# Three pairs of split-weight buffers instead of four, and three raw weight buffers instead of two

**Profile.** The page is one execution under the profiler, slowest core; times in us unless marked ns, Lnnn a source line. Parts: engine busy times, 40 slices in busy tenths (PEclk is TensorE's granted clock), DMA queues, the critical chain, the costliest instruction groups (busy, mean ns, idle before and its releaser), DMA issues.

```text
span 1372.6 us, 21266 instructions
## 1 busy us (share of the span) xinstructions
PE 1359.2 (99%) x8272; PEld 1345.0 (98%) x8272; DVE 934.4 (68%) x1642; ACT 686.5 (50%) x992; POOL 197.3 (14%) x200
## 2 busy tenths in 40 slices
PE   9999999999999999999999999999999999999997
PEld 7999999999999999999999999999999999999997
DVE  7999655668985456789744567887445589964443
ACT  7565444355664444566633445665333556653332
POOL 2003021110031211001212110012220200130001
PEclk9999999999999999999999999999999999999999
DMA  6544533247535333464363335653532366534337
GB/s 211 143 127 124 207 124 118 98 129 208 134 109 210 120 123 108 130 193 137 108 222 109 122 108 147 177 149 124 191 122 96 137 174 201 178 108 173 117 99 95
DMA packets 140259, 195.91 MB, mean 143 GB/s; under 512 B 83712, under 2 KB 100480, under 8 KB 138496
## 3 DMA queue, kind: packets, MB, share of 16 engines
q1 hardware_dynamic: 140160, 194.56, 46.4%
HBM read 174.91 MB, written 19.61 MB: 142 GB/s over the span
## 4 chain that ended last, share of the span: by engine, by line
PE 90%; DVE 6%; DMA 1%; issue 1%; ACT 1%; SPq 1%; DVEq 0%; ACTq 0%
PE Z L519 28%; PE Z L521 28%; PE Z L520 28%; DVE wlo L1031 1%; DMA wraw<-w_all 1%; PE B L668 1%; PE B L658 1%; PE B L575 1%; DVE xres L1430 1%; PE B L552 0%; DVE snew L1191 0%; DMA ktm<-k_blocks 0%; DVE h_b L1071 0%; PE B L519 0%; PE B L521 0%
## 5 line engine op out<-in xcount | busy, mean ns | idle before, releaser
L1031 DVE TENSOR_TENSOR wlo<-wraw,whi 128x1024 fp32r<-128x1024 f32 x280 | 366.8, 1310 | 299.5 <-ACT whi L796 299.3
L519 PE MATMUL Z<-hhi,whi 128*128 128x416 f32 x1576 | 554.3, 352 | 0.0
L520 PE MATMUL Z<-hlo,whi 128*128 128x416 f32 x1576 | 549.4, 349 | 0.0
L521 PE MATMUL Z<-hhi,wlo 128*128 128x416 f32 x1576 | 549.4, 349 | 0.0
L796 ACT ACTIVATE whi<-wraw 128x1024 fp32r<-128x1024 f32 x280 | 295.6, 1057 | 442.2 <-PE Z L521 390.7
L519 PEld LDWEIGHTS Z<-hhi,whi 128*128 128x128 f32 x1576 | 295.9, 188 | 1.6 <-issue 0.6
L520 PEld LDWEIGHTS Z<-hlo,whi 128*128 128x128 f32 x1576 | 296.0, 188 | 0.5
L521 PEld LDWEIGHTS Z<-hhi,wlo 128*128 128x128 f32 x1576 | 295.8, 188 | 0.2
L521 PE MATMUL Z<-mhi,wlo 128*128 128x416 f32 x320 | 112.3, 351 | 0.0
L520 PE MATMUL Z<-mlo,whi 128*128 128x416 f32 x320 | 111.9, 350 | 0.0
L519 PE MATMUL Z<-mhi,whi 128*128 128x416 f32 x320 | 111.5, 348 | 0.0
(11 more groups left out here) (252 smaller groups left out, 1558.5 us busy)
## 6 DMA issues: line engine op xcount, KB each, us to landing
wraw<-w_all SPq DMA_DIRECT2D x280, 512.0 KB, 3.5
xres<-xT SPq DMA_DIRECT2D x5, 1664.0 KB, 7.1
xin<-xT SPq DMA_DIRECT2D x4, 1664.0 KB, 7.9
yT<-xres SPq DMA_DIRECT2D x4, 1664.0 KB, 8.8
v_blocks<-h_vt SPq DMA_DIRECT2D x80, 52.0 KB, 3.0
vtm<-v_blocks SPq DMA_DIRECT2D x20, 192.0 KB, 3.8
ktm<-k_blocks SPq DMA_DIRECT2D x20, 192.0 KB, 3.4
k_blocks<-kt SPq DMA_DIRECT2D x64, 52.0 KB, 1.9
```

What stands on the lines that cost most here:

```text
L519: pe.matmul(out, wh, xh, start=first, stop=False)
L520: pe.matmul(out, wh, xl, start=False, stop=False)
L521: return pe.matmul(out, wl, xh, start=False, stop=final)
L1031: dve.tensor_tensor(wlo[n % RING][:], raw(t, n)[:], whi[n % RING][:].bitcast(F32), ALU.subtract).then_inc(wlo_made, 1)
```

**Starting point.**

| what | before |
|---|---|
| time, median of 3 runs | 1376.33 us (1374.49 to 1376.78) |
| the profiled execution: its time / its span | 1374.77 us / 1372.6 us |
| PE busy | 1359.2 us (99%) |
| DVE busy | 934.4 us (68%) |
| ACT busy | 686.5 us (50%) |
| POOL busy | 197.3 us (14%) |
| DVE busy, 60 to 100 us (first tile) | 37.02 of 40 us |
| DVE busy, 280 to 550 us (second tile) | 182.51 of 270 us |
| DVE busy, 1180 to 1190 us (last tile) | 9.85 of 10 us |
| `ktm<-k_blocks`, 192 KB, issue to landing | 3.4 us (median of 20) |
| `vtm<-v_blocks`, 192 KB, issue to landing | 3.8 us (median of 20) |
| granted TensorE clock | 0.998 of full speed |

**Computes.**

```python
def _layer(x, s0, buf0, pos0, lb, norm_g, w_in, hgrn_norm_g, w_proj_a, w_pool, pool_scale, w_proj_b, w_out):
    h = _rmsnorm(x, norm_g)
    z = h @ w_in
    q, f, i, g_a, u, g_b, m_a, m_b = jnp.split(z, ...)
    fgate = lb + (1.0 - lb) * jax.nn.sigmoid(f.astype(jnp.float32))
    logf, kin = jnp.log(fgate), 1.0 - fgate
    qf = jax.nn.silu(q.astype(jnp.float32)) * (DK ** -0.5)
    o, s_new = _hgrn2_chunked(hd(qf), hd(kin), hd(i), hd(logf), s0)
    o = _rmsnorm(o, hgrn_norm_g) * jax.nn.silu(hd(g_a))
    y_a = o.reshape(B, T, W_A) @ w_proj_a
    pooled = _multiscale_pool(u, buf0, pos0)
    yb = (pooled @ w_pool) * pool_scale * jax.nn.silu(g_b)
    y_b = yb @ w_proj_b
    merged = jax.nn.sigmoid(m_a) * y_a + jax.nn.sigmoid(m_b) * y_b
    return x + merged @ w_out, s_new, new_buf
```

**Change tried.**

`RING`, the number of pairs `whi`/`wlo`, goes from 4 to 3, and with it `AHEAD` from 3 to 2: in slot s, ACT and DVE now split unit s + 2. `RAW`, the number of raw buffers, goes from 2 to 3: in slot s, SyncE waits for the `wlo` of unit s as before, and loads unit s + 3. As 56 is no multiple of 3, the buffers are counted through the tiles. The start is fitted to it. No arithmetic is added or taken away.

```diff
@@ -40,12 +40,12 @@
 WINDOWS = (2, 4, 8, 16)
 EPS = 1e-6
 QSCALE = float(P) ** -0.5
-RAW = 2
-RING = 4
+RAW = 3
+RING = 3
 AHEAD = RING - 1
 EARLY = 4
 WARM = 4
-FIRST = EARLY + 2
+FIRST = EARLY + 1
 
 
 UNITS = [(kind, h) for h in range(H) for kind in "fqig"]
@@ -350,9 +350,17 @@
         def b5_done(t, use, h):
             return nth(t, len(B5_USES), B5_USES.index((use, h)))
 
+        def ring(t, n):
+
+            return (t * NU + n) % RING
+
+        def raw_at(t, n):
+
+            return (t * NU + n) % RAW
+
         def raw(t, n):
 
-            return wraw0[n - RAW] if first(t) and RAW <= n < EARLY else wraw[n % RAW]
+            return wraw0[n - RAW] if first(t) and RAW <= n < EARLY else wraw[raw_at(t, n)]
 
         def raw_landed(engine, t, n):
 
@@ -361,7 +369,9 @@
             elif first(t) and n < EARLY:
                 engine.wait_ge(w0_landed[n - RAW], 16)
             else:
-                engine.wait_ge(w_landed[n % RAW], 16 * (t * (NU // RAW) + n // RAW))
+                unit = t * NU + n
+                skipped = len([u for u in range(RAW, EARLY) if u % RAW == unit % RAW])
+                engine.wait_ge(w_landed[unit % RAW], 16 * (unit // RAW + 1 - skipped))
 
         def s_value(t, last, h, i):
 
@@ -392,12 +402,13 @@
                     sp.dma_start(cst[:], consts).then_inc(cst_landed, 16)
                 if i == 0:
                     sp.dma_start(wraw[0][:], w_all[0]).then_inc(w_landed[0], 16)
-            sp.dma_start(wraw[1][:], w_all[1]).then_inc(w_landed[1], 16)
+            for n in range(1, RAW):
+                sp.dma_start(wraw[n][:], w_all[n]).then_inc(w_landed[n], 16)
             for n in range(RAW, EARLY):
                 sp.dma_start(wraw0[n - RAW][:], w_all[n]).then_inc(w0_landed[n - RAW], 16)
             sp.dma_start(wpl[:], w_pool).then_inc(wpl_landed, 16)
             for n in range(EARLY, FIRST):
-                sp.wait_ge(wlo_made, n - EARLY + 1)
+                sp.wait_ge(wlo_made, n - RAW + 1)
                 sp.dma_start(wraw[n % RAW][:], w_all[n]).then_inc(w_landed[n % RAW], 16)
             def tile(t, last):
                 for s in range(NU):
@@ -413,7 +424,7 @@
                     if (n < NU or not last) and not (first(t) and n < FIRST):
 
                         sp.wait_ge(wlo_made, nth(t, NU, s))
-                        sp.dma_start(wraw[n % RAW][:], w_all[n % NU]).then_inc(w_landed[n % RAW], 16)
+                        sp.dma_start(wraw[raw_at(t, n)][:], w_all[n % NU]).then_inc(w_landed[raw_at(t, n)], 16)
                     if s == 29 and not last:
 
                         sp.wait_ge(ylo_made, nth(t, 8, 7))
@@ -685,7 +696,7 @@
                 for i, (k, hi, lo, ready, value) in enumerate(blocks):
                     if ready is not None:
                         pe.wait_ge(ready, value)
-                    mm = part(s, out, k, hi, lo, i == 0, i == len(blocks) - 1)
+                    mm = part(t, s, out, k, hi, lo, i == 0, i == len(blocks) - 1)
                 mm.then_inc(acc_done, 1)
 
             def opened(t, acc):
@@ -693,9 +704,9 @@
                 n = ACC[acc]
                 pe.wait_ge(z_read[n % NZ], t * (NA // NZ) + n // NZ)
 
-            def part(s, out, k, hi, lo, first, final):
+            def part(t, s, out, k, hi, lo, first, final):
                 c = slice(k * P, (k + 1) * P)
-                return three(out, (whi[s % RING][:, c], wlo[s % RING][:, c]), (hi[:], lo[:]), first, final)
+                return three(out, (whi[ring(t, s)][:, c], wlo[ring(t, s)][:, c]), (hi[:], lo[:]), first, final)
 
             def tile(t, last):
                 for s, (kind, i) in enumerate(UNITS):
@@ -724,10 +735,10 @@
                                 for k in range(KD - 1):
                                     if u == 0:
                                         pe.wait_ge(mlo_made, nth(t, KD, k))
-                                    part(s + u, Z[ACC[("out", u)] % NZ][:, 0:T], k, mhi[k], mlo[k], k == 0, False)
+                                    part(t, s + u, Z[ACC[("out", u)] % NZ][:, 0:T], k, mhi[k], mlo[k], k == 0, False)
                             pe.wait_ge(mlo_made, nth(t, KD, KD - 1))
                             for u in range(2):
-                                part(s + u, Z[ACC[("out", u)] % NZ][:, 0:T], KD - 1, mhi[KD - 1], mlo[KD - 1], False,
+                                part(t, s + u, Z[ACC[("out", u)] % NZ][:, 0:T], KD - 1, mhi[KD - 1], mlo[KD - 1], False,
                                      True).then_inc(acc_done, 1)
                     elif kind == "out":
                         product(t, s, (kind, i), [(k, mhi[k], mlo[k], None, None) for k in range(KD)])
@@ -793,7 +804,7 @@
             def split(t, n):
 
                 raw_landed(act, t, n)
-                act.activation(whi[n % RING][:], raw(t, n)[:], ACT.Copy).then_inc(whi_made, 1)
+                act.activation(whi[ring(t, n)][:], raw(t, n)[:], ACT.Copy).then_inc(whi_made, 1)
 
             def x_square(t, k):
 
@@ -1028,7 +1039,7 @@
             def split(t, n):
 
                 dve.wait_ge(whi_made, nth(t, NU, n))
-                dve.tensor_tensor(wlo[n % RING][:], raw(t, n)[:], whi[n % RING][:].bitcast(F32),
+                dve.tensor_tensor(wlo[ring(t, n)][:], raw(t, n)[:], whi[ring(t, n)][:].bitcast(F32),
                                   ALU.subtract).then_inc(wlo_made, 1)
 
             def values(t, h):
@@ -1504,7 +1515,6 @@
             split(0, 3)
             bounds()
             split(0, 4)
-            split(0, 5)
             dve.wait_ge(masks, MASKS)
             dve.wait_ge(xrs_made, 1)
             dve.wait_ge(lb_made, LB_STEPS)
```

**Predicted.** The prediction took TensorE to bound the kernel, busy 1359.2 of 1372.6 us. From 1376.3 us it added 7.5 (first tile), 5 (last) and 2 (middle tiles) to reach 1391 us, between 1381 and 1404.

**Outcome.** New time over old: 1.0133, so slower.

| what | before | after |
|---|---|---|
| time, median of 4 runs each | 1376.21 us (1374.49 to 1376.78) | 1394.01 us (1390.94 to 1395.8) |
| ratio after / before | | 1.0133, 95% interval 1.0121 to 1.0145 |
| the profiled execution: its time / its span | 1374.77 / 1372.6 us | 1390.94 / 1388.8 us |
| matmuls | 8272 | 8272 |
| granted TensorE clock | 0.998 | 0.996 |

The account below looks back on a forecast made before the run.

Parts of the forecast that it names:

- TensorE bounds the kernel, and only new waits count: Whole kernel: TensorE is busy 1359.2 of 1372.6 us and no matmul is added, so only new waits add time.
- The split itself can afford to come a unit later: Splits of all units: one unit later is affordable, since a unit lasts some 4.5 us and a split 2.3.
- The reads go out 6.5 us later, from the end of the split two slots on, and in the first tile ktm comes 1.5 us late: SyncE's queue, first tile: weight load, vtm and ktm go out from 87.6 instead of 81.1 us; TensorE waits 1.5 us.
- Every head of the first tile pays, the first one 3 us, 7 to 8 us in all: First tile: VectorE work between is nearly rigid, so each head pays; the first, already waiting, 3 us; 7 to 8 us total.
- The middle tiles give some 2 us: Three middle tiles: lighter VectorE; some tenths for most heads, 1 us for a first head, some 2 us in all.
- The last tile gives 5 us, through vtm that VectorE wants: Last tile: vtm lands at 1171.3 us, VectorE starts 1.5 to 2 us late; four heads, 7 us less slack, say 5.
- The earlier weight loads bring nothing back: Weight loads, whole kernel: their earlier issue gains nothing, as TensorE did not wait for them.

**Why the prediction was right, and where its terms were off.**

The main cause is the order of SyncE's queue. The queue may issue a head's reads of values and keys only after it has seen the low half of the split of unit 4h+8, and giving up one pair of split buffers moves that split two slots later in VectorE's program. The weight loads of TensorE waited 14.4 us for ktm after the change and 1.0 us before. With the reads put ahead of that wait and nothing else undone the changed kernel took 1375.15 us (1.0002 of before, 0.9993 to 1.0012). With the reads put that late in the old kernel, all buffers as before, it took 1392.35 us (1.0124, 1.0107 to 1.0141).

- *TensorE bounds the kernel, and only new waits count.* Right: 8272 matmuls in both, and the span grew by 16.2 us, which the starts of the 20 heads' products follow from head to head.
- *The split itself can afford to come a unit later.* Right: with three pairs and the reads moved the time is that of before, and no steady wait of TensorE for a split appears.
- *The reads go out 6.5 us later, from the end of the split two slots on, and in the first tile ktm comes 1.5 us late.* Right for the head it was read from: the issue moved by 6.4 us and the product by 1.5 us. The Trainium skill, DMA: Bandwidth & Descriptors, section Anatomy of one DMA — SWDGE (gpsimd) path, says there of DMA engines that they do not wait on semaphores, and that any such wait happens on the issuing sequencer before dispatch. The trace of SyncE's queue agrees: nothing leaves the queue until the `wlo` has ended at 89.28 us, and then a weight load and four reads leave within 2.4 us.
- *Every head of the first tile pays, the first one 3 us, 7 to 8 us in all.* This term was wrong, it was 3.3 us. The step that failed is that each head pays: I took the one head that I had read for all four. From the split behind the keys to the split that now frees the queue VectorE needs 4.8, 5.2, 7.3 and 5.3 us in the four heads of the first tile before the change, and I had read the third. The second and fourth head, with 5.2 and 5.3 us, added 0.0 and 0.1 us. For the first head I forecast 3 us because it waited already; it added 1.7 us. Its wait for ktm grew only from 0.62 to 1.73 us, and the other 0.6 us were lost in the first 10 us of the kernel, where TensorE waited for the first `whi`.
- *The middle tiles give some 2 us.* Too small, it was 5.5 us. The terms beside it, 1 us for each first head and tenths for the others, make over 3 us by themselves. The three first heads took 1.5, 1.2 and 1.2 us and the nine others 1.6 us together.
- *The last tile gives 5 us, through vtm that VectorE wants.* The mechanism was right: for the head that was read the issue of vtm moved by 5.7 us (1181.30 - 1162.03 less the 13.5 us that the tile stood behind; 5.5 forecast) and VectorE's `vs` came 2.2 us late. The size was 7.6 us. Missing was ktm, for which TensorE's weight loads waited 4.6 us in this tile as well, and the clock: behind a wait of 2.0 us it fell to 1.2 GHz for one stretch (granted clock 0.50 and then 0.67 in two slices of 2 us), which cost 1.7 us. The Trainium skill, TensorE: Matmul & The Clock Gate, Part 1, says that the gate sets the clock by how busy the engine has recently been; the trace agrees, the fall follows the longest idle stretch in the middle of the run.
- *The earlier weight loads bring nothing back.* Right: with three pairs and the old two raw buffers the kernel took 1390.63 us (1.0113 of before, 1.0098 to 1.0128), no more than with three (1.0133).

The queue, the wait and the way of the change were foreseen; that the sum came so near, 1391 us against 1394.01, is in part luck: one term too large (7.5 us for 3.3) stood against two too small (2 for 5.5 and 5 for 7.6). The profiled execution, at 1390.94 us, was the fastest of the four. What the others lost on top was not profiled.

**What to carry to other kernels.**

When a buffer ring shrinks, it is not enough to ask whether the consumer still gets its data in time: look at everything else that waits on the same counter. An in-order DMA queue that waits for "unit s is done" before a prefetch also holds back each unrelated transfer behind that wait, so latency-critical reads belong ahead of a wait for a prefetch with slack; here that move alone brought back the whole 1.3%. And where a stall is worked out for one pass of a loop, read the interval in every pass before multiplying.

**What the runs showed of the hardware that was not expected.**

- A single idle stretch of TensorE of 2.0 us, in a run that was otherwise 98% busy, was followed by half the granted clock from about 1136 to 1139 us and so cost 1.7 us more. The same came at the same place in the kernel with three pairs and two raw buffers, behind a wait of 2.3 us, and in the old kernel with the late reads behind a wait of 2.7 us at 49.6 us. Shorter waits, of 1.7, 1.3 and 1.3 us in the changed kernel, passed without it. But in the old kernel with the late reads the clock also fell at 1164 us, behind two waits of 1.4 and 0.4 us close together, so the length of one wait alone does not tell.
- In these kernels a small transfer landed later when it went out right behind a 512 KB weight load. The 52 KB stores of the keys took 1.9 us to landing (median) where the queue had last issued weights some microseconds earlier, and 3.1 us in the changed kernel, where a weight load leaves 0.4 us ahead of them. The other runs fall on the same sides: 1.9 us in the old kernel with the late reads, 3.2 us with three pairs and two raw buffers. The 192 KB ktm read took 3.3 us behind such a load and 2.3 us in the kernel with the reads moved ahead of it; there it also goes out later behind the read of vtm (2.5 us in place of 1.0 us for the head shown), and which of the two it is no run tells apart. From the page's DMA issues, first after, then with the reads moved:

```profile
vtm<-v_blocks SPq DMA_DIRECT2D x20, 192.0 KB, 3.7
ktm<-k_blocks SPq DMA_DIRECT2D x20, 192.0 KB, 3.3
k_blocks<-kt SPq DMA_DIRECT2D x64, 52.0 KB, 3.1
```

```profile
vtm<-v_blocks SPq DMA_DIRECT2D x20, 192.0 KB, 2.7
ktm<-k_blocks SPq DMA_DIRECT2D x20, 192.0 KB, 2.3
k_blocks<-kt SPq DMA_DIRECT2D x64, 52.0 KB, 3.1
```
